# Modulation weights of a two-block transformer kernel: four SBUF places instead of two, sums in other buffers, other neighbours in the first block

### What does this kernel compute?

```python
def modulate(x, mod, j):
    shift, scale = mod[:, 3 * j], mod[:, 3 * j + 1]
    return x * (1 + scale[:, None, :]) + shift[:, None, :]
...
def half_ffn_sublayer(x, mod, j, wi, wo, g, b):
    y = 0.5 * swiglu(modulate(x, mod, j), wi, wo)
    return post_norm_update(x, y, mod, j, g, b)
...
        mod_lat = (silu_c @ mod_w[i] + mod_b[i]).reshape(-1, N_MOD, D_MODEL)
```

### What does the change do?

The parts get lists of places, taken from one or two tiles, and the sums a list of two places. All stages but `mod0a` get four places. Part i+4 is now issued at the place in SP's queue where part i+2 was, and waits for the products of part i as before. At the start of a stage four parts are issued together where there were two. `mod0a` keeps two places in `spare`, but its sums lie in `decay` and `row_g`; the table `decay` is loaded later, by a stage of its own, and the loads of two rows of constants change places. In the first block the ticks are now 28: `k_mem`, `q_mem`, `gate2`, `br2`, `q_da`, `k_da`, `v_da`, and none in `mem`.

```diff
@@ Modulation @@
-        self.acc = acc.rearrange("p (s v n) -> p s v n", s=2, n=BANK)
-        self.slots = ring.rearrange("p (s k n) -> p s k n", s=2, k=2)
+        self.acc = [part for tile in acc for part in self.parts(tile, BANK * self.vectors(0))]
+        self.slots = [part for tile in ring for part in self.parts(tile, 2 * BANK)]
...
-        for i in range(2):
+        for i in range(len(self.slots)):
             self.k.load_later(self, i)
...
-                if 4 * n + q + 2 < 4 * len(self.chunks):
-                    self.k.load_later(self, 4 * n + q + 2)
+                if 4 * n + q + len(self.slots) < 4 * len(self.chunks):
+                    self.k.load_later(self, 4 * n + q + len(self.slots))
...
-        s.wait_ge((self.name, "read", i - 2), *(self.free if i < 2 else []))
+        slot = i % len(self.slots)
+        s.wait_ge((self.name, "read", i - len(self.slots)), *(self.free if i < len(self.slots) else []))
@@ LoadDecay, new; the load leaves Begin @@
+    def pool(self, s):
+        s.wait_ge(*self.free)
+        s.dma(self.m["decay"][:], self.d["decay"].rearrange("p h w n -> p (h w n)"), "ld_decay", ("ld", "decay"))
@@ Program @@
-        self.mod0a = Modulation(k, "mod0a", 0, range(4), spare, m["mg"][:], [], RAW_SLOTS + SPLIT_SLOTS - 2.5)
+        self.mod0a = Modulation(k, "mod0a", 0, range(4), [spare], [m["decay"][:], m["row_g"][:]], [], RAW_SLOTS + SPLIT_SLOTS - 2.5)
+        self.load_decay = LoadDecay(k, "load_decay", [("mod0a", "pe")])
...
-        self.br2 = Branch(k, "br2", self.yt2, 2, "b2", "gate2", True, [("mod0a", "pe"), ("mod0a", "dve")])
-        self.lam = Lambda(k, "lam", [("gate2", "dve"), ("mod0a", "dve"), ("turn_rows", "turned", 1)], [("mem", "pe")])
+        self.br2 = Branch(k, "br2", self.yt2, 2, "b2", "gate2", True, [])
+        self.lam = Lambda(k, "lam", [("gate2", "dve"), ("turn_rows", "turned", 1)], [("mem", "pe")])
...
-        self.mod0b = Modulation(k, "mod0b", 0, range(4, 6), m["b2"][:], spare,
-                                [("mod0a", "pe"), ("ret_norm", "dve"), ("merged_t", "turned"), ("router", "logits")])
+        self.mod0b = Modulation(k, "mod0b", 0, range(4, 6), [m["b2"][:], m["b4"][:]], [spare],
+                                [("mod0a", "pe"), ("ret_norm", "dve"), ("br1", "dve"), ("merged_t", "turned"),
+                                 ("router", "logits")])
...
-        self.mod0c = Modulation(k, "mod0c", 0, range(6, 10), m["b2"][:], m["b4"][:], [("gather4", "pe"), ("mod0b", "pe")])
+        self.mod0c = Modulation(k, "mod0c", 0, range(6, 10), [m["b2"][:], spare], [m["b4"][:]],
+                                [("gather4", "pe"), ("experts", "pe"), ("mod0b", "pe")])
...
-        self.mod0d = Modulation(k, "mod0d", 0, range(10, 18), m["b2"][:], spare,
+        self.mod0d = Modulation(k, "mod0d", 0, range(10, 18), [m["b2"][:], spare], [m["decay"][:]],
...
-        self.mod1a = Modulation(k, "mod1a", 1, range(9), m["b2"][:], m["decay"][:],
+        self.mod1a = Modulation(k, "mod1a", 1, range(9), [m["b2"][:], spare], [m["decay"][:]],
...
-        self.mod1b = Modulation(k, "mod1b", 1, range(9, 18), m["b2"][:], m["decay"][:],
+        self.mod1b = Modulation(k, "mod1b", 1, range(9, 18), [m["b2"][:], spare], [m["decay"][:]],
@@ run @@
-        pace = Pace(chain(self.mod0a), self.mod0a.steps(), 18)
-        for _ in chain(self.k_mem, self.q_mem, self.mem, self.gate2):
-            pace.tick()
+        pace = Pace(chain(self.mod0a), self.mod0a.steps(), 28)
+
+        def beside(*stages):
+            for _ in chain(*stages):
+                pace.tick()
+        beside(self.k_mem, self.q_mem)
+        go(self.mem)
+        beside(self.gate2)
+        go(self.yt2)
+        beside(self.br2)
+
+        go(self.lam)
+        beside(self.q_da, self.k_da, self.v_da)
         pace.rest()
-        go(self.yt2, self.br2)
-
-        go(self.lam, self.q_da, self.k_da, self.v_da)
+        go(self.load_decay)
```

More of the change, by code:

```diff
@@ L981, in pool @@
         s.wait_ge(*self.row_free)
-        s.dma(self.m["row_c"][:, 0:4 * DA_DK], self.d["da_lambda"][0].rearrange("a b -> (a b)").partition_broadcast(P),
+        s.dma(self.m["row_b"][:, 0:4 * DA_DK], self.d["da_lambda"][0].rearrange("a b -> (a b)").partition_broadcast(P),
               "ld_lambda", ("ld", "lambda"))
@@ L988, in dve @@
         lam, tmp = self.m["lam"], self.m["sm"][:, 0, 0:2 * DA_DK].rearrange("p (a n) -> p a n", a=2)
-        v = self.m["row_c"][:, 0:4 * DA_DK].rearrange("p (a b n) -> p a b n", a=2, b=2)
+        v = self.m["row_b"][:, 0:4 * DA_DK].rearrange("p (a b n) -> p a b n", a=2, b=2)
         s.wait_ge(("ld", "lambda"), *self.free)
@@ L1076, in dve @@
             ps, sm = self.k.ps(self.scores[h][0]), self.m["sm"][:, h % 2, :]
-            s.wait_ge((self.name, "scored", h), ("ld", "tables"), (self.name, "mixed", h - 2), *self.free)
+            s.wait_ge((self.name, "scored", h), ("ld", "decay"), (self.name, "mixed", h - 2), *self.free)
             s.then_inc(s.e.tensor_tensor(sm[:, 0:2 * P], ps[:, 0:2 * P], decay[:, h, :], ALU.mult), "dve_out")
@@ L1864, in __init__, with parts @@
                       1: [[mg[:, 0, :]], [mg[:, 1, :]], [b4[:, 0, :]]]}[layer]
+    def parts(self, tile, n):
+        return [tile[:, i:i + n].rearrange("p (k n) -> p k n", n=BANK) for i in range(0, tile.shape[1], n)]
     def steps(self):
@@ L1930, in dve @@
                 for v in range(self.vectors(n)):
-                    out = self.acc[:, slot, v, :]
+                    out = self.acc[slot][:, v, :]
                     for j in range(2):
                         kk = 2 * q + j
-                        w, col = self.slots[:, i % 2, j, :], self.m["cvec"][:, v, kk:kk + 1]
+                        w, col = self.slots[i % len(self.slots)][:, j, :], self.m["cvec"][:, v, kk:kk + 1]
                         s.wait_ge(("own", self.name, "product", n, v))
@@ L1945, in dve @@
                         s.wait_ge((self.name, "bias", n), ("own", self.name, "product", n, v))
-                        s.then_inc(s.e.tensor_tensor(self.acc[0:1, slot, v, :], self.acc[0:1, slot, v, :], bias,
+                        s.then_inc(s.e.tensor_tensor(self.acc[slot][0:1, v, :], self.acc[slot][0:1, v, :], bias,
                                                      ALU.add), "dve_out", (self.name, "products", n, v))
@@ L1982, in sums @@
             use = self.use[n, v]
-            ps, acc = self.k.ps(use[0]), self.acc[:, n % 2, v, :]
+            ps, acc = self.k.ps(use[0]), self.acc[n % 2][:, v, :]
             s.wait_ge((self.name, "products", n, self.vectors(n) - 1), "ones", self.k.empty(use))
@@ L2554, in pool @@
         s.dma(m["dist"][:], d["dist"], "ld_tables", ("ld", "tables"))
-        s.dma(m["decay"][:], d["decay"].rearrange("p h w n -> p (h w n)"), "ld_tables", ("ld", "tables"))
         s.dma(m["window"][:], d["window"], "ld_tables", ("ld", "tables"))
@@ L2561, in pool, with __init__ @@
         s.dma(m["r_fold"][0:2 * N_ROUTE, :], d["r_fold"], "ld_tables", ("ld", "tables"))
+        yield
+class LoadDecay(Stage):
+    def __init__(self, k, name, free):
+        super().__init__(k, name)
+        self.free = free
+    def pool(self, s):
+        s.wait_ge(*self.free)
+        s.dma(self.m["decay"][:], self.d["decay"].rearrange("p h w n -> p (h w n)"), "ld_decay", ("ld", "decay"))
         yield
@@ L2650, in __init__ @@
                                     [("mem", "pe"), ("lam", "sums")])
-        self.gate0 = Gates(k, "gate0", self.x_t, 0, "b4", [("yt2", "turned")], "row_c", [("lam", "read")])
+        self.gate0 = Gates(k, "gate0", self.x_t, 0, "b4", [("yt2", "turned")], "row_c", [("mod0a", "dve")])
         self.da_norm = DifferentialNorm(k, "da_norm", tok("b3"), "da")
@@ L2661, in __init__ @@
                              [("yt0", "turned"), ("br0", "dve")])
-        self.ret_norm = RetentionNorm(k, "ret_norm", tok("b3"), "ret", tok("b2"), [("silu", "act")], [("gate2", "dve")])
+        self.ret_norm = RetentionNorm(k, "ret_norm", tok("b3"), "ret", tok("b2"), [("silu", "act")], [("lam", "read"), ("mod0a", "pe")])
         self.yt1 = Lhs(k, "yt1", tok("b3"), [("ret_norm", 0), ("ret_norm", 1)], "yt", [("ret", "pe")])
```

2 lines of the change are left out of this document (1 added, 1 removed).

### Where does the old version spend its time?

The page is one execution under the profiler, slowest core; times in us unless marked ns, Lnnn a source line. Parts: engine busy times, 40 slices in busy tenths (PEclk is TensorE's granted clock), DMA queues, the critical chain, the costliest instruction groups (busy, mean ns, idle before and its releaser), DMA issues.

```text
span 2307.5 us, 24742 instructions
## 1 busy us (share of the span) xinstructions
PE 2057.1 (89%) x9742; PEld 1699.0 (74%) x9742; DVE 1551.0 (67%) x1938; ACT 997.9 (43%) x1164; POOL 94.5 (4%) x120
## 2 busy tenths in 40 slices
PE   6889889999998999989799987778988897978997
PEld 6879668778877877777677865567777676767885
DVE  4854674677667788578767778866666666666454
ACT  4343553454445666443343344653332432344432
POOL 1000000000000000000000000620000000000000
PEclk9989889999999999899899998899999898989999
DMA  8636335545655899666467754026776576725551
GB/s 295 218 122 207 131 115 187 184 146 193 220 191 201 307 317 340 219 217 238 130 218 265 251 183 160 1 91 234 243 240 213 192 245 215 258 85 170 192 183 37
DMA packets 270483, 453.03 MB, mean 196 GB/s; under 512 B 11872, under 2 KB 141152, under 8 KB 270368
## 3 DMA queue, kind: packets, MB, share of 16 engines
q1 hardware_dynamic: 264016, 434.67, 55.2%
q0 software_dynamic: 5664, 14.61, 2.1%
q10 hardware_dynamic: 688, 2.16, 0.2%
HBM read 450.35 MB, written 1.05 MB: 196 GB/s over the span
## 4 chain that ended last, share of the span: by engine, by line
PE 54%; DVE 20%; DMA 14%; ACT 5%; issue 4%; POOL 1%; SPq 1%; DVEq 0%; ACTq 0%
PE bank L2107 16%; PE bank L467 12%; DMA b<-in_mod_w 12%; PE bank L2134 10%; DVE lo L260 7%; PE bank L1742 3%; PE bank L523 3%; PE bank L1765 2%; ACT hi L251 2%; DVE decay L1939 2%; DMA raw<-in_w 1%; POOL work L918 1%; PE bank L337 1%; DVE mg L1939 1%; PE bank L1644 1%
## 5 line engine op out<-in xcount | busy, mean ns | idle before, releaser
L260 DVE TENSOR_TENSOR lo<-raw,hi 128x2048 fp32r<-128x2048 f32 x342 | 779.1, 2285 | 294.3 <-ACT hi L251 293.1
L251 ACT ACTIVATE hi<-raw 128x2048 fp32r<-128x2048 f32 x342 | 650.8, 1909 | 408.7 <-PE bank L2134 244.3
L2107 PE MATMUL bank<-hi,xt_hi 128*128 128x512 f32 x1008 | 403.5, 400 | 9.7 <-DVE xt_lo L396 9.7
L2107 PE MATMUL bank<-hi,xt_lo 128*128 128x512 f32 x1008 | 397.0, 394 | 0.0
L2107 PE MATMUL bank<-lo,xt_hi 128*128 128x512 f32 x1008 | 396.2, 393 | 0.0
L2134 PE MATMUL bank<-hi,ht_hi 128*128 128x512 f32 x504 | 176.4, 425 | 59.9 <-DVE ht_lo L2193 59.9
L2107 PEld LDWEIGHTS bank<-hi,xt_hi 128*128 128x128 f32 x1008 | 191.9, 190 | 49.7 <-issue 11.4
L2107 PEld LDWEIGHTS bank<-hi,xt_lo 128*128 128x128 f32 x1008 | 191.4, 190 | 41.6
L2107 PEld LDWEIGHTS bank<-lo,xt_hi 128*128 128x128 f32 x1008 | 191.9, 190 | 38.9 <-issue 0.2
L2134 PE MATMUL bank<-lo,ht_hi 128*128 128x512 f32 x504 | 170.2, 413 | 0.0
L2134 PE MATMUL bank<-hi,ht_lo 128*128 128x512 f32 x504 | 169.2, 411 | 0.0
(11 more groups left out here) (383 smaller groups left out, 3116.4 us busy)
## 6 DMA issues: line engine op xcount, KB each, us to landing
raw<-in_ffn_wi SPq DMA_DIRECT2D x220, 512.0 KB, 5.0
raw<-in_w SPq DMA_DIRECT2D x80, 1024.0 KB, 6.6
b<-in_mod_w SPq DMA_DIRECT2D x128, 512.0 KB, 6.0
raw<-in_ffn_wo SPq DMA_DIRECT2D x55, 1024.0 KB, 4.9
raw<-in_w_in SPq DMA_DIRECT2D x40, 1024.0 KB, 5.1
raw<-in_w SPq DMA_DIRECT2D x32, 512.0 KB, 4.5
raw<-in_w_branch SPq DMA_DIRECT2D x12, 1024.0 KB, 5.2
raw<-in_w_mem_kv SPq DMA_DIRECT2D x8, 1024.0 KB, 6.5
```

The source lines that it names most:

```text
L251: s.then_inc(s.e.activation(self.m["hi"][:, n % SPLIT_SLOTS, 0:used], self.m["raw"][:, n % RAW_SLOTS, 0:used], ACT.Copy), "act_hi", ("hi", n))
L260: s.then_inc(s.e.tensor_tensor(self.m["lo"][:, n % SPLIT_SLOTS, 0:used], self.m["raw"][:, n % RAW_SLOTS, 0:used], self.m["hi"][:, n % SPLI ...
L2107: last = s.e.matmul(ps[:], a[:, kk, tok], b[:, j, :], start=(kk == 0 and p == 0), stop=(kk == KD - 1 and p == 2))
```

### How long did it take before?

| | us |
|---|---|
| runs shown, median (lowest, highest) | 2306.5 (2300.22, 2311.35) |
| the profiled execution, its own time | 2309.3 |
| its span, from first to last instruction | 2307.5 |
| PE busy | 2057.1 |
| DVE busy | 1551.0 |
| ACT busy | 997.9 |
| mean granted TensorE clock, of full speed | 0.936 |

### Did it help?

Faster: a run takes 4.0% less time than it did.

The changed kernel takes 2210.5 us (median of four, 2205.1 to 2218.8), the kernel before beside it 2303.4: a ratio of 0.960 with an interval of 0.955 to 0.964, or 92.9 us less. The forecast was 2221, and 85.9 us less. The profiled execution is the fastest of the four (2205.1, span 2203.3), the profiled one of before lies high in its runs, and so their spans differ by 104.2 us, 11 more than the medians.

The account below looks back on a forecast made before the run. The PE waits on late modulation parts through in-order DVE in a load loop slightly slower than the PE. Gains 32.7 + 25.5 + 10.1 + 3 + 14.6 = 85.9 us off 2306.5 give 2220.6, say 2221; range 2200 to 2262.

Parts of the forecast that it names:

- The loop: Feed-forward stages: product, split, SP's issues, landing take 10.8 us, 5.4 per step with two places, 2.7 with four.
- Splitting a stage's excess: x_ffn2, x_ffn3, x_ffn0: excess idle time plus slower down products against x_ffn5; gains 32.7, 25.5, 10.1 us.
- The part that remained at a stage's start: Feed-forward starts: the first part's landing stays; 2.3 us left in x_ffn0, 2.26 in x_ffn2, 7.9 in x_ffn3.
- `last`: Stage last: DVE waited 5.2 us for parts; gain between 0 and 5.2 us, taken as 3.
- The first block: Memory attention without products between softmax steps: 47.2 to 25.6 us, less 7 for moved sums; gain 14.6, between 0 and 22.7.
- the best case of 19.2: mem: the PE's own 25.6 us of attention work at full clock instead of 0.75 would take 19.2 us.
- The moved sums: First block: 64 matmuls, 10.5 us, move into plain products as PE time; 5.3 us at full clock, taken as 7.
- The range: Whole kernel: 2200 to 2262 us, said to hold half the three stages' promise with nothing from the first block.
- A: Feed-forward stages: in-order DVE becomes the bound at 0.73 busy; 2239 us, or 2253 without first-block gain; chance 0.13.
- B: Feed-forward stages: loads become the bound if the queue gives only 242 GB/s; 2273 us; chance 0.07.
- C: Feed-forward stages: the change doesn't reach the wait, parts being late for another reason; 2296 to 2306 us; chance 0.05.
- D: Three stages: slower, as more parts in front delay 99 weight pieces by 1 us each; 2320 us; chance 0.03.

Follow-up runs that it names:

- the one-place run: Changed kernel with one place for the parts in every stage but the first block, each part's load one weight piece earlier: 2289.7 us beside 2306.3.

### Why was the prediction right, and where it was off?

**The loop.** Right in its place and its arithmetic. The 5.4 us for a step with two places were 5.5 in the trace, and with 24.5 us ahead of the first product and 13.1 behind the last, the 193.6 us of the steps make up the stage. With four places the loop no longer counts: the steps take 4.6 us where it allows 2.7. Waits for parts after the first of a stage are gone in the feed-forwards, and the first ones are 25.8 us (forecast: under 30 in all). The prediction looks for these at line 1939, but they are at line 1937, so the 147.3 us that it starts from hold none of them; with the 50.3 us there it would have been 197.6. The PE's wait for `ht_lo` fell to 14.6 (forecast 15), the clock in `x_ffn2` rose to 0.99 (0.98) and its rate to 269 GB/s (270). `x_ffn2`, `x_ffn3` and `x_ffn0` took 199.6, 204.2 and 201.3 us (forecast 200, 207 and 201). Splitting a stage's excess into idle time and slower down products, each against `x_ffn5`, gave 32.7, 25.5 and 10.1; measured were 33.1, 28.0 and 9.3.

But the loop had two handles, and the prediction looked at one. It says itself that the split and SP's order are in the loop; taking the split out of it is worth as much as doubling the places. Of the landing in its sum, 6.0 us, the one-place run shows that it moves with what else is under way (3.9 us), so the sum holds for the order in which it was read, and not for another. The part that remained at a stage's start, which the prediction left in its sums (2.3, 2.3 and 7.9 us), was then mostly won by the earlier issue and the earlier first parts (2198.6 us against 2210.5).

**`last`.** The term was 3 us with an upper end of 5.2; it was 7.1, in the traces with four places and either first block. The end was too low: it priced the waits, 5.2 us, and left out that the PE works slower after gaps, although the same sum had counted that in the feed-forwards. In the windows 3.4 us of the 7.1 is idle time and 3.7 is busy time at a clock of 0.97 instead of 0.95.

**The first block.** Its term was 14.6; the run with the new first block alone gained 15.7 in the median, and in the traces `ctx_ffn` starts 21.1 us earlier. The steps in it were off in both directions, and that their sum came near is in part luck. `mem` was to go to 25.6 us and went to 17.4, below even the best case of 19.2. The three groups of matmuls of the earlier trace rows are now

```profile
L674 PE MATMUL bank<-b,at 128*128 128x256 f32 x32 | 8.3, 387 | 0.6 <-ACT at L603 0.6
L647 PE MATMUL bank<-b 128*128 128x256 f32 x32 | 7.8, 381 | 0.8 <-ACT b L2635 0.8
L586 PE MATMUL bank<-ident,work 128*128 128x128 f32 x16 | 3.1, 273 | 0.0
```

which add up to the 19.2 of the full clock, and the window shows the PE busy for 16.01: matmuls of a pipeline overlap, so a sum over groups is more than the time they take. And the forecast took the clock as it was in the window, 0.75, though the run with half of the products shows it rising with the gaps gone; it is 1.00 now. The full clock stood only in its best end. Against that, of the 29.2 us that `mem` lost (46.6 to 17.4) 10.3 were given back by the end of `v_da` (18.9 us earlier there). The moved sums are 7.8 of these (forecast 7; its best end of 5.3 is half of the 10.5 us, but the window's clock of 0.75 makes it 7.9):

```profile
L1993 PE MATMUL bank<-ones,row_g 128*128 128x1 f32 x32 | 4.1, 257 | 0.0
L1993 PE MATMUL bank<-ones,decay 128*128 128x1 f32 x32 | 3.7, 245 | 0.0
```

The products cost nothing beside the plain ones, as forecast: from 160.0 to 236.5 us the PE was busy in all 76.50 us. The last 32 sums stand in a row from 224.1 to 228.1, and behind them the clock fell:

```profile
228.00:237.00 9.00, 8.53 (x25) 6.42 (x24) 2.36 (x2) 1.03 (x2) 2.14 (x4) 0.66 0.82 259
```

The other 2.5 us lie there: from 207.8 to 236.5 us `v_da` takes 24.7 us without the 4.0 of the sums, and 22.0 us before. The 2.2 us by which `ctx_ffn` is earlier still than the end of `v_da` were not traced.

**Not in the sum.** Between `ctx_ffn` and `last` the changed kernel was 6.1 us shorter (244.1 against 250.2). The run with half the products, which changes nothing there, had 244.5, the one with a quarter of the sums 249.3, and all other traces lie between 244.1 and 250.2: that is how executions differ, and no gain of the change. With it the 104.2 us of the two spans come together: 21.1 + 6.1 + 7.1 + 9.3 + 33.1 + 28.0 is 104.7.

**The range.** Its upper end is said to hold half of the three stages' gain with nothing from the first block; by the terms of the sum that is 2306.5 - 34.2 - 3 = 2269, above the 2262.

**The rivals.** A (DVE becomes the bound) falls: in-order DVE reached 154.36 of 199.58 us, 0.77, where the rival stopped at 0.73. B (loads) falls: 269 GB/s where it allowed 242. C falls, since the places alone brought 71.8 us. D falls: ACT's waits for raw pieces of `in_w` went from 14.4 to 11.1 us, and in `x_ffn2` no piece of the feed-forward's weights was waited for. One wait is new, 5.7 us of ACT for a piece of `in_attn_wqkv` behind `x_ffn0`; the run with two places and the new first block has it too (5.8), so it does not come from four parts in front. The rule that stood with D, from the Trainium skill ("DMA: Bandwidth & Descriptors", Queues, rings and completion order), that an engine takes the descriptors of a ring in order, agrees with the landings: of the four parts issued together at the start of `x_ffn2` in the changed kernel, the first two have a median of 6.4 us and the last two of 7.9. Only landings of this kind bear on it here; no run tested the order.

### What carries over to other kernels?

When a load is late, write its loop down from the timelines, and look at what its issue stands behind in the queue before giving it more buffers: here moving the issue by one piece, with the two old places, did as much as doubling the places. Work for an in-order engine that has nothing to do with a latency chain belongs beside dense work, not between the chain's steps. And price a stage that has gaps at the clock that it will have without them.

### What did the hardware show that was not expected?

The landing of one and the same 512 KB load, issued at the same place of the queue, has a median of 3.9 us with one place and 5.8 with two, and 6.0 with two at the old place, so a landing read from a crowded queue is no latency of its own. What in the traffic makes the difference was not separated; with one place the stage also moved less (235 GB/s against some 270).

The clock also fell out of time in which the profile shows the PE busy: 32 sums with one output column each, 4 us in a row, were followed by a granted clock of 0.66 over 9 us, which is between the two levels. The six other runs with the new first block show it at the same place, with 0.67 to 0.84 over the 9 us behind these sums. Where 16 stood in a row (152.64 to 154.48) the window around them shows 1.00:

```profile
136.10:160.00 23.90, 23.90 (x113) 19.92 (x114) 18.13 (x21) 11.91 (x8) 0.66 (x2) 1.00 0.66 222
```

In the six other runs the 9 us behind such a row of 16 are at 1.00 too. No run changed the sums there, so that they are the cause is not shown.
